# The second half of each token tile's residual sum is computed on VectorE instead of GpSimd

## The chip, the cores and the metric

The kernel runs on the 8 cores of one Trainium2 chip, one batch element per core, with no exchange between the cores. The metric is the device time in microseconds of the slowest core, the median of several runs. Engines are named as in the profile: PE is TensorE, DVE is VectorE, ACT is ScalarE, POOL is GpSimd, SP is SyncE (here it only issues DMAs).

## The reference

Two layers work on 2048 latent tokens and 256 context tokens of width 1024 per core. What matters here is the shape of a layer (l runs over both, the context is updated in layer 0 only):

```
h = rms_norm(x, g_pre_mix[l]) * (1 + sc1) + sh1
y = token_mixer(h, hc, ...)            # attention, two convolution groups, output projection
x = x + gt1 * rms_norm(y, g_post_mix[l])
h = rms_norm(x, g_pre_ffn[l]) * (1 + sc2) + sh2
x = x + gt2 * rms_norm(conv_ffn(h, w_up[l], w_ffn_dw[l], w_down[l]), g_post_ffn[l])
```

The change touches the outer sum of the two lines that begin with `x = x +`. It is run twice per layer for every tile of 128 tokens.

## The kernel before

**Tiles.** The tokens are 18 tiles of 128 (16 latent, 2 context). The residual stream x is held in float32 in DRAM and comes into one of three buffers XT (128 x 1024) when a tile needs it. A tile has a running number u; its buffer is XT[u % 3]. The second layer drops the context tiles, so 18 + 18 + 16 + 16 = 68 tiles pass through the residual sum in one run.

**Stages of a layer.** First the input projection (PE reads the transposed activations HT). Then the mixer: attention scores, exponentials and values, a 31-tap convolution on PE, a 3-tap one on DVE, and behind them the tail. The tail takes groups of four tiles: group norm, output projection (`wo`, two halves of 512 columns in the PSUM banks 2 and 3), the residual sum, the norm for the FFN, eight transposes and the copies into HT (`ht` on ACT, `hd` on DVE). Then the FFN in two halves of tokens: the up projection (22 blocks of two channel tiles; each PSUM segment is read three times, by `tap0` on ACT and `tap1` and `tap2` on DVE; `silu` is on ACT and the product `gt` on POOL), and the down projection (`down`, 22 matmuls for each half of 512 columns, about 9.5 us per tile). The last tiles of the mixer's tail lie beside the first blocks of the up projection.

**What happens to one tile's y.** `psq` (ACT, two halves) squares y and sums it. `pss` and `pms` (DVE, one column each) join the halves. `prs` (POOL) takes the power -1/2. `post` (DVE, two halves of 512 columns) computes y * rstd * gate from PSUM into TMP[t1] and with that frees the PSUM bank. `res` (POOL, two halves) adds TMP[t1] to XT. Then `x_out` (a DMA from SP) stores the tile, and, where a norm follows, `sq` (ACT), `ms` (DVE), `rstd` (POOL) and `xn` (DVE) make the normalised tile XN for the transposes.

**Order of the work.** Every engine runs its instructions in the order in which they were written, with waits on semaphores. That order is written by a planner, `stage_order` (line 169): each piece of work is a chain that yields the engine it needs next and the events it waits for, and `weave` always takes the chain that can start first by the planner's own clock. `step(kind, (engine, cost, event))` books a cost on that clock. `spawn(chain, TR)` gives a chain a head start of 0.1 us in this choice. `hold` and `take` say which earlier event frees a buffer: TMP[t1] is freed by `res` of the same half. The planner's costs decide only the order; the times on the chip are what they are. Both halves of `res` are booked on POOL at 1.35 us, one after the other.

**Lines.** In the profile the instructions of helpers have the helper's line: PE matmuls L980, transposes L998, ACT activations L1148, DVE tensor_tensor L1296, DVE scalar_tensor_tensor L1304 (`post` is the form TMP<-psf,STAT,GB; the taps are the forms BIG<-psf,VEC,BIG), POOL powers L1509, POOL `res` L1574, POOL `gt` L1598. `sq` reads XT and waits for the event named by `src`, which is the second half of `res`.

Of the kernel before, what the change touches and what calls it, by code (L numbers as in the profile page):

```python
# [145 lines left out]
def act(n):  # L146
    return 0.07 + n / 1200
# [6 lines left out]
TR = -0.1  # L154
# [7 lines left out]
def stage_order():  # L162
# [20 lines left out]
    def step(kind, *spent, **p):  # L183


        order.append((kind, p))
        t = at[0]
        for engine, us, event, *landing in spent:
            t = max(t, now[engine])
            now[engine] = t = t + us  # L190
            if landing:
                wire[0] = t = max(t + 2.0, wire[0]) + landing[0]
            else:
                t += LAG[engine]
            done[event] = t
# [419 lines left out]
    def post(l, u, i, w, yb, final, y, t1, normed):  # L615
        for hf in range(2):
            yield "ACT", [y[hf], hold("tmp", t1[hf]), ("gb", l, w)]
            step("psq", ("ACT", act(512) + 0.15, ("psq", u, hf)), u=u, hf=hf, yb=yb, y=y[hf], t1=t1[hf], t_free=take("tmp", t1[hf], "res", u, hf))
        yield "DVE", [("psq", u, 1)]
        step("pss", ("DVE", 0.16, ("pss", u)), u=u)  # L620
        yield "DVE", [("pss", u)]
        step("pms", ("DVE", 0.16, ("pms", u)), u=u)
        yield "POOL", [("pms", u)]
        step("prs", ("POOL", 0.5, ("prs", u)), u=u)
        for hf in range(2):
            yield "DVE", [("prs", u)]
            step("post", ("DVE", 0.7, ("post", u, hf)), l=l, w=w, u=u, i=i, hf=hf, yb=yb, t1=t1[hf])
            posted[0] = ("post", u, hf)
            spawn(residual(u, hf, t1[hf]), TR)
        yield "SP", [("res", u, 1), ("res", u, 0)]  # L630
        slots[u % 3] = [("x_st%d" % (u % 3), u)] + ([("xn", u)] if normed else [])
        step("x_out", ("SP", 0.1, ("x_st%d" % (u % 3), u), 1.8), u=u, i=i, final=final)
        if not final:
            stored[i] = ("x_st%d" % (u % 3), u)

    def residual(u, hf, t1):
        yield "POOL", [("post", u, hf), ("res", u, 0) if hf else None]
        step("res", ("POOL", 1.35, ("res", u, hf)), u=u, hf=hf, t1=t1)

    def finish(l, u, i, w, yb, final, y, t1, t, gid):  # L640
        if gid is not None:
            spawn(norm(u, t, ("res", u, 1), gid), TR)
        yield from post(l, u, i, w, yb, final, y, t1, gid is not None)

    def tail(l, nT):
# [193 lines left out]
def emit(known):  # L839
# [20 lines left out]
    with st:  # L860
# [272 lines left out]
        def act_program(act):  # L1133
# [23 lines left out]
            def sq(u, t, src, xn_free):  # L1157
                free(xn_free)
                w.wait_ge(*after(*src))
                run(XN[:, t, :], XT[u % 3][:], AF.Square, accum=stat(4 * t)).then_inc(*mark("sq", u))  # L1160

            def ht(gid, k, f, tiles, which):
# [125 lines left out]
        def dve_program(dve):  # L1288
# [177 lines left out]
            def post(l, w, u, i, hf, yb, t1):  # L1466
# [4 lines left out]
                stt(TMP[t1][:, :], psf[yb + hf][:, :], stat(sc + 3), GB[:, r, hf * 512:(hf + 1) * 512],  # L1471
                    ALU.mult, ALU.mult).then_inc(*mark("post", u, hf))

            wait = w.wait_ge

            def tap1(l, half, p, gv, si, seg, f, ct, **_):
# [7 lines left out]
            def tap2(l, half, p, gv, si, seg, f, ct, ur, c_free, **_):  # L1484
# [6 lines left out]
                if right == 0:  # L1491
# [4 lines left out]
            w.wait_ge(*after("const"))  # L1496
            through({"modc": modc, "ab": ab, "ms": ms, "xn": xn, "nln": nln, "diag": diag, "rotm0": rotm0, "rotm1": rotm1, "uc": uc, "pp": pp,
                     "hb": hb_, "mu": mu, "cen": cen, "nrm": nrm, "aff": aff, "zc": zc, "hd": hd, "gsq": gsq, "gmul": gmul, "short3": short3, "shortz": shortz,
                     "za": za, "pss": pss, "pms": pms, "post": post, "tap1": tap1, "tap2": tap2})

        def pool_program(pool):
            w = Waiter(pool)
# [101 lines left out]
        def sp_program(sp):  # L1604
# [32 lines left out]
                sp.dma_start(out=XT[s][:], in_=src).then_inc(*landed("x_ld%d" % s, u))  # L1637

            def x_out(u, i, final):
                w.wait_ge(*after("res", u, 1))  # L1640
                dst = d_out if final else d_xs
                sp.dma_start(out=dst[i * 128:(i + 1) * 128, :], in_=XT[u % 3][:]).then_inc(*landed("x_st%d" % (u % 3), u))
                if final:
                    outs.append(u)
# [149 lines left out]
```

## Time and profile before

| What | Value |
|---|---|
| Median of 3 runs | 2064.53 us (2063.34 to 2066.08) |
| The profiled execution: time | 2083.83 us |
| The profiled execution: span of its slowest core | 2082.3 us (all cores 2059.3 to 2082.3) |
| PE, DVE, ACT, POOL busy | 87%, 53%, 47%, 30% of the span |
| Mean granted TensorE clock of that core | 0.944 of full speed |
| `res` on POOL | 136 instructions, 176.7 us busy, 1318 ns each |
| `post` on DVE | 136 instructions, 95.8 us busy, 746 ns each |

The times of rows are microseconds from the start of the slowest core's span. A group of instructions is given as line, engine, operation, what it writes and reads, how many, busy time, mean duration, idle time of its engine just before it and who ended that. In the chain that ended last, the span is followed back from its last instruction, at each step to what released it.

### The profile page before, as it was taken

To read this page: it belongs to the slowest core of one execution; us is meant where nothing else is said; L and a number is where in the kernel's file an instruction comes from. 1 tells how busy PE (TensorE), PEld (TensorE's weight loads), DVE (VectorE), ACT (ScalarE), POOL (GpSimd) and SP (SyncE) were. 2 spreads that over 40 slices of the span, in tenths; PEclk is the share of its full clock that TensorE was granted. 3 is DMA by queue.
4 is the path that set the end of the run, shared out by engine and by line. 5 is a ranking of instruction groups with operands and counts; after the bars stand their busy time and mean duration, and the time that the engine had idled before them with its cause. 6 is when DMAs were issued, how large, how long until landed. Compare 5 with 4: busy or idle time off the path is not lost.

```text
span 2082.3 us, 34566 instructions; the slowest of 8 cores (2059.3 to 2082.3 us)
## 1 busy us (share of the span) xinstructions
PE 1817.1 (87%) x11290; PEld 922.1 (44%) x11290; DVE 1108.3 (53%) x2206; ACT 987.3 (47%) x1783; POOL 617.8 (30%) x598
## 2 busy tenths in 40 slices
PE   1598995898778999999999589988889799999997
PEld 1253442443434554455544244434434455445543
DVE  2214152565567883289942313456647688228841
ACT  2533453676554553355542322567775455125531
POOL 1113121333233333333323202112334233334332
PEclk9898997998889999999999789999989999999998
DMA  9657368535449533243423854032223943326521
GB/s 176 144 92 145 62 61 93 133 101 132 97 128 160 92 62 83 90 94 70 71 53 102 60 103 71 11 64 79 82 84 101 180 80 54 92 91 122 83 56 75
DMA packets 57070, 194.12 MB, mean 93 GB/s; under 512 B 14144, under 2 KB 14528, under 8 KB 54848
## 3 DMA queue, kind: packets, MB, share of 16 engines
q0 software_dynamic: 25056, 106.05, 32.7%
q1 hardware_dynamic: 31840, 85.87, 13.4%
q8 instruction: 95, 1.56, 0.3%
q14 instruction: 79, 0.65, 0.1%
HBM read 262.25 MB, written 35.68 MB: 143 GB/s over the span
## 4 chain that ended last, share of the span: by engine, by line
PE 66%; DMA 10%; DVE 7%; ACT 6%; issue 5%; another core or an unknown queue 3%; POOL 2%; DVEq 0%; POOLq 0%; ACTq 0%; SPq 0%
PE psf L980 65%; DVE BIG L1304 5%; DMA BIG<-wada 3%; DMA BIG<-wup 3%; ACT BIG L1148 3%; DMA BIG<-win 2%; ACT TMP L1148 1%; ACT HT L1148 1%; PE psf L998 1%; POOL STAT L1509 1%; DMA BIG<-wout 1%; DVE TMP L1304 1%; ACT XN L1148 1%; DMA XT<-x 0%
## 5 line engine op out<-in xcount | busy, mean ns | idle before, releaser
L980 PE MATMUL psf<-HT,BIG 128*128 128x386 bf16 (+5 forms) x4960 | 910.2, 345 | 60.7 <-DMA BIG<-win 24.5
L980 PE MATMUL psf<-BIG 128*128 128x512 bf16 (+9 forms) x3590 | 735.4, 371 | 75.9 <-ACT BIG L1148 29.6
L980 PEld LDWEIGHTS psf<-HT,BIG 128*128 128x128 bf16 x4960 | 487.4, 99 | 470.2 <-issue 95.4
L1304 DVE SCALAR_TENSOR_TENSOR BIG<-psf,VEC,BIG 128x448 f32<-128x448 f32 (+5 forms) x968 | 573.1, 625 | 98.5 <-ACT BIG L1148 69.8
L980 PEld LDWEIGHTS psf<-BIG 128*128 128x128 bf16 (+2 forms) x3590 | 303.4, 101 | 483.3 <-issue 207.9
L1148 ACT ACTIVATE BIG<-psf,VEC 128x384 f32<-128x384 f32 (+2 forms) x484 | 282.5, 587 | 280.7 <-PE psf L980 275.5
L1148 ACT ACTIVATE TMP<-psf 128x512 f32<-128x512 f32 (+1 forms) x156 | 92.0, 590 | 385.3 <-PE psf L980 382.8
L1148 ACT ACTIVATE BIG<-psf 128x512 bf16<-128x512 f32 (+2 forms) x362 | 197.9, 585 | 132.6 <-PE psf L980 131.6
L1598 POOL TENSOR_TENSOR BIG<-BIG 128x1152 bf16<-128x1152 bf16 (+1 forms) x88 | 197.0, 2239 | 165.6 <-DVE BIG L1304 165.6
L1509 POOL TENSOR_TENSOR STAT<-STAT,NHALF 128x1 f32<-128x1 f32 x138 | 88.4, 644 | 530.5 <-DVE STAT L1301 520.6
L1574 POOL TENSOR_TENSOR XT<-XT,TMP 128x512 f32<-128x512 f32 x136 | 176.7, 1318 | 67.1 <-DVE TMP L1304 67.0
L1296 DVE TENSOR_TENSOR STAT<-STAT 128x1 f32<-128x1 f32 x68 | 11.9, 175 | 265.2 <-ACT TMP L1148 265.2
L1148 ACT ACTIVATE BIG<-BIG 128x1152 bf16<-128x1152 bf16 (+3 forms) x124 | 120.1, 968 | 22.8 <-DVE BIG L1304 20.6
L1585 POOL DMA_DIRECT2D BIG<-wup x88 | 51.7, 588 | 253.5 <-PE psf L980 243.6
L1304 DVE SCALAR_TENSOR_TENSOR TMP<-psf,STAT,GB 128x512 f32<-128x512 f32 x136 | 95.8, 746 | 41.6 <-POOL STAT L1509 37.5
L1148 ACT ACTIVATE HT<-psf,AB 128x512 bf16<-128x512 bf16 (+1 forms) x116 | 82.4, 740 | 65.4 <-DVE AB L1317 32.7
L998 PE MATMUL psf<-IDENT,XN 128*128 128x128 bf16 x560 | 57.5, 237 | 40.7 <-ACT HT L1148 22.1
L1148 ACT ACTIVATE XN<-XT 128x1024 bf16<-128x1024 f32 x70 | 73.4, 1050 | 24.6 <-POOL XT L1574 7.3
L1550 POOL DMA_DIRECT2D BIG<-win x32 | 18.0, 564 | 194.4 <-PE psf L980 188.2
L1301 DVE TENSOR_SCALAR STAT<-STAT 128x1 f32<-128x1 f32 x138 | 20.9, 152 | 102.7 <-ACT XN L1148 95.6
L980 PE MATMUL psf<-BIG,ONESB 128*64 128x512 bf16 (+3 forms) x496 | 74.1, 322 | 0.0
L980 PE MATMUL psf<-CCB,BIG 128*128 128x2 bf16 x768 | 25.8, 164 | 52.1 <-DMA BIG<-wada 45.3
(78 smaller groups left out, 1012.9 us busy)
## 6 DMA issues: line engine op xcount, KB each, us to landing
BIG<-wup POOLq DMA_DIRECT2D x88, 512.0 KB, 5.7
xs_scratch<-XT SPq DMA_DIRECT2D x52, 512.0 KB, 2.6
XT<-xs_scratch SPq DMA_DIRECT2D x51, 512.0 KB, 3.7
BIG<-wada POOLq DMA_DIRECT2D x40, 512.0 KB, 7.5
XT<-x SPq DMA_DIRECT2D x32, 512.0 KB, 5.9
BIG<-win POOLq DMA_DIRECT2D x32, 512.0 KB, 6.3
BIG<-wdn POOLq DMA_DIRECT2D x4, 2816.0 KB, 25.9
out<-XT SPq DMA_DIRECT2D x16, 512.0 KB, 2.6
```

Source lines behind the costliest of these rows:

```text
L980: return pe.matmul(out, lhsT, rhs, start=start, stop=stop, skip_group_check=True)
L998: i = pe.transpose(psb[f][:, t * 128:(t + 1) * 128], XN[:, t, k * 128:(k + 1) * 128], IDENT[:])
L1148: return act.activation(out=out, in_=in_, func=func, **kw)
L1296: return dve.tensor_tensor(out=out, in0=in0, in1=in1, op=op)
L1301: return dve.tensor_scalar(out=out, in0=in0, scalar1=s1, scalar2=s2, op0=op0, op1=op1)
L1304: return dve.scalar_tensor_tensor(out=out, in0=in0, scalar=s, in1=in1, op0=op0, op1=op1)
L1509: return pool.tensor_tensor(out=out, in0=in_, in1=NHALF[:, 0:1], op=ALU.pow)
L1550: pool.dma_start(out=WIN[buf][:, :, :], in_=wv).then_inc(*landed("win%d" % buf, l, half, bi))
L1574: pool.tensor_tensor(out=x, in0=x, in1=TMP[t1][:, :], op=ALU.add).then_inc(*mark("res", u, hf))
L1585: pool.dma_start(out=WUP[p % 3][:, :, :], in_=wuv).then_inc(*landed("wup%d" % (p % 3), l, half, p))
L1598: pool.tensor_tensor(out=GT[:, p, 0:width], in0=CROW[ub][:, 0:width], in1=CROW[ub + 1][:, 0:width], op=ALU.mult).then_inc(*mark("gt", l, h ...
```

## The change

The first half of the residual sum stays on POOL (`res`). The second half becomes a new instruction `resd` on DVE, with the same operands and the same size, booked in the planner at the same 1.35 us. Whoever waited for the second `res` now waits for `resd`, and where the whole tile is needed (`sq`, `x_out`) for `res` of the first half too. The second half no longer waits for the first in the planner. TMP of the second half is freed by `resd`.

```diff
-            step("psq", ..., t_free=take("tmp", t1[hf], "res", u, hf))
+            step("psq", ..., t_free=take("tmp", t1[hf], ("res", "resd")[hf], u, hf))
...
-        yield "SP", [("res", u, 1), ("res", u, 0)]
+        yield "SP", [("resd", u, 1), ("res", u, 0)]
...
     def residual(u, hf, t1):
-        yield "POOL", [("post", u, hf), ("res", u, 0) if hf else None]
-        step("res", ("POOL", 1.35, ("res", u, hf)), u=u, hf=hf, t1=t1)
+        engine, name = (("POOL", "res"), ("DVE", "resd"))[hf]
+        yield engine, [("post", u, hf)]
+        step(name, (engine, 1.35, (name, u, hf)), u=u, hf=hf, t1=t1)
...
-            spawn(norm(u, t, ("res", u, 1), gid), TR)
+            spawn(norm(u, t, ("resd", u, 1), gid), TR)
...
                 w.wait_ge(*after(*src))
+                if src[0] == "resd":
+                    w.wait_ge(*after("res", u, 0))
...
+            def resd(u, hf, t1):
+                wait(*after("x_ld%d" % (u % 3), u))
+                wait(*after("post", u, hf))
+                x = XT[u % 3][:, hf * 512:(hf + 1) * 512]
+                tt(x, x, TMP[t1][:, :], ALU.add).then_inc(*mark("resd", u, hf))
...
             def x_out(u, i, final):
-                w.wait_ge(*after("res", u, 1))
+                w.wait_ge(*after("res", u, 0))
+                w.wait_ge(*after("resd", u, 1))
```

## Rows read from the trace of the kernel before

**Rows 1.** The page: the span, and the engines' busy time.
```profile
span 2082.3 us, 34566 instructions; the slowest of 8 cores (2059.3 to 2082.3 us)
PE 1817.1 (87%) x11290; PEld 922.1 (44%) x11290; DVE 1108.3 (53%) x2206; ACT 987.3 (47%) x1783; POOL 617.8 (30%) x598
```
**Rows 2.** The page: the chain that ended last, by engine.
```profile
PE 66%; DMA 10%; DVE 7%; ACT 6%; issue 5%; another core or an unknown queue 3%; POOL 2%; DVEq 0%; POOLq 0%; ACTq 0%; SPq 0%
```
**Rows 3.** Busy time by stretch: column names, mixers, start of up, an up half, down.
```profile
core 5: us, PE busy (x) PEld busy (x) DVE busy (x) ACT busy (x) POOL busy (x), PEclk, DMA share, GB/s
355.00:596.00 241.00, 196.15 (x1563) 94.12 (x1564) 140.95 (x283) 150.96 (x307) 77.84 (x85) 0.88 0.48 117
1406.00:1577.00 171.00, 145.13 (x998) 65.17 (x997) 99.92 (x175) 119.37 (x237) 48.27 (x47) 0.92 0.23 76
1577.00:1605.00 28.00, 27.81 (x155) 14.79 (x153) 23.41 (x45) 18.43 (x35) 18.10 (x18) 1.00 0.38 103
1870.00:2003.00 133.00, 132.98 (x693) 67.65 (x692) 119.25 (x219) 73.04 (x108) 52.45 (x42) 1.00 0.51 92
811.00:886.00 75.00, 72.48 (x351) 33.43 (x350) 19.07 (x43) 23.10 (x50) 25.91 (x29) 0.98 0.25 94
```
**Rows 4.** Instructions of line L1574 (`res`): durations, and who waited for it.
```profile
L1574 POOL TENSOR_TENSOR XT<-XT,TMP x136: 1254/1267/1719, 355.3 to 2071.6; 128x512 f32<-128x512 f32 x136
  ACT XN L1148: 7.3, 9
```
**Rows 5.** Timeline of the last tile, DVE, POOL and the store's issue.
```profile
2069.53 1.41 DVE L1304 SCALAR_TENSOR_TENSOR TMP<-psf,STAT,GB 128x512 f32<-128x512 f32 x2 [0.80 <-POOL STAT L1509]
2070.42 2.48 POOL L1574 TENSOR_TENSOR XT<-XT,TMP 128x512 f32<-128x512 f32 x2 [1.00 <-DVE TMP L1304]
2072.97 0.33 SPq L1642 DMA_DIRECT2D out<-XT  x1
```
**Rows 6.** Timeline in the first mixer: DVE, then POOL of the same microseconds.
```profile
363.26 0.68 DVE L1296 TENSOR_TENSOR TMP<-TMP 128x512 f32<-128x512 f32 x1
364.45 1.41 DVE L1304 SCALAR_TENSOR_TENSOR TMP<-psf,STAT,GB 128x512 f32<-128x512 f32 x2 [0.51 <-POOL STAT L1509]
365.78 1.39 DVE L1296 TENSOR_TENSOR TMP<-TMP 128x512 f32<-128x512 f32 x1
367.17 2.54 DVE L1304 SCALAR_TENSOR_TENSOR BIG<-BIG,VEC 128x512 f32<-128x512 bf16 x2
365.36 2.94 POOL L1574 TENSOR_TENSOR XT<-XT,TMP 128x512 f32<-128x512 f32 x2 [0.46 <-DVE TMP L1304]
```
**Rows 7.** Groups by shape: DVE tensor_tensor with both inputs in SBUF, float32.
```profile
L1296 DVE TENSOR_TENSOR TMP<-TMP 128x512 f32<-128x512 f32 x32 | 29.7, 959 | 3.3 <-ACT TMP L1148 2.8
```
**Rows 8.** Timeline before the FFN of layer 0: DVE, POOL, DVE, PE.
```profile
586.98 1.40 DVE L1304 SCALAR_TENSOR_TENSOR TMP<-psf,STAT,GB 128x512 f32<-128x512 f32 x2
587.87 2.48 POOL L1574 TENSOR_TENSOR XT<-XT,TMP 128x512 f32<-128x512 f32 x2 [1.98 <-DVE TMP L1304]
589.30 1.80 DVE L1296 TENSOR_TENSOR TMP<-BIG 128x256 bf16<-128x256 bf16 x4 [0.92 <-POOL XT L1574]
572.56 2.67 POOL L1574 TENSOR_TENSOR XT<-XT,TMP 128x512 f32<-128x512 f32 x2 [1.01 <-DVE TMP L1304]
574.03 0.53 DVE L1301 TENSOR_SCALAR HT<-psf,AB 128x512 bf16<-128x512 bf16 x1
574.71 0.58 PE L998 MATMUL psf<-IDENT,XN 128*128 128x128 bf16 x4 [0.88 <-DVE HT L1301]
```
**Rows 9.** The chain in 1868 to 2003 us, by line; then DVE's timeline at its start.
```profile
by line: DVE BIG L1304 59.4%; ACT BIG L1148 19.8%; issue 13.6%; DVE BIG L1492 5.1%; DVEq L71 1.7%; ACTq L71 0.3%; DVE TMP L1304 0.3%
...
1868.45 1.40 DVE L1304 SCALAR_TENSOR_TENSOR TMP<-psf,STAT,GB 128x512 f32<-128x512 f32 x2
1869.76 1.86 DVE L1304 SCALAR_TENSOR_TENSOR BIG<-psf,VEC,BIG 128x448 bf16<-128x448 f32 x3
```
**Rows 10.** Who waited for whom, all of the span: us, times, longest.
```profile
PE psf L980 <- DMA BIG<-win: 24.5, 2, 20.3
...
PE psf L980 <- DVE TMP L1296: 12.9, 9, 5.6
...
PE psf L980 <- DVE BIG L1304: 10.7, 6, 3.4
...
PE psf L980 <- DVE TMP L1304: 6.4, 7, 1.5
```

More of the change, by code:

```diff
@@ L617, in post @@
             yield "ACT", [y[hf], hold("tmp", t1[hf]), ("gb", l, w)]
-            step("psq", ("ACT", act(512) + 0.15, ("psq", u, hf)), u=u, hf=hf, yb=yb, y=y[hf], t1=t1[hf], t_free=take("tmp", t1[hf], "res", u, hf))
+            step("psq", ("ACT", act(512) + 0.15, ("psq", u, hf)), u=u, hf=hf, yb=yb, y=y[hf], t1=t1[hf], t_free=take("tmp", t1[hf], ("res", "resd")[hf], u, hf))
         yield "DVE", [("psq", u, 1)]
@@ L1498, in dve_program @@
                      "hb": hb_, "mu": mu, "cen": cen, "nrm": nrm, "aff": aff, "zc": zc, "hd": hd, "gsq": gsq, "gmul": gmul, "short3": short3, "shortz": shortz,
-                     "za": za, "pss": pss, "pms": pms, "post": post, "tap1": tap1, "tap2": tap2})
+                     "za": za, "pss": pss, "pms": pms, "post": post, "resd": resd, "tap1": tap1, "tap2": tap2})
         def pool_program(pool):
```

## The prediction

> **What bounds the kernel now.** I read the page first: PE is busy 1817.1 of 2082.3 us, DVE 1108.3, POOL 617.8 [rows 1]. POOL has room and DVE is only half used, so the averages decide nothing. The chain that ended last lies on PE for 66%, on DVE for 7% and on POOL for only 2%, some 42 us [rows 2]. That 2% is all that POOL could give back, and it holds the powers as well as `res`. Then I read busy time by stretch, because a tile passes `res` in three kinds of surroundings [rows 3]. Beside the down projection (811 to 886 us) DVE is busy 19.07 of 75 us and PE 72.48: PE alone sets the pace. In the two mixers DVE is busy 140.95 of 241 and 99.92 of 171 us, both 58%, and PE 81% and 85%: no engine is full, what counts is the wait that happens to end last. In the up projection (1870 to 2003 us) PE is busy all the time and DVE 119.25 of 133 us, and the chain runs through DVE there, 59.4% of it on the taps [rows 9]: two engines at their limit.
>
> **What one tile pays and gets.** The last tile shows the sequence undisturbed [rows 5]. `post` starts at 2069.53, its two halves end at 2070.94. `res` starts at 2070.42; the pair takes 2.48, so x is whole at 2072.90, and the store is issued at 2072.97. After the change POOL's half ends at about 2071.69 (2070.42 plus one median `res` of 1.267, [rows 4]). `resd` can start at 2070.94. The trace of before has no `resd`; the nearest row is a DVE tensor_tensor of the same size and type with both inputs in SBUF. It takes 0.68 when POOL adds nothing [rows 6], and 0.959 in the mean of 32 [rows 7].
>
> The difference is the point. At 365.78 such an instruction begins while POOL's first `res` (from 365.36) runs, and takes 1.39. POOL's first half ends at about 365.36 + 1.27 = 366.63; 1.39 - 0.68 = 0.71 of waiting puts DVE's true start at 366.49, so DVE did nothing until POOL was through. POOL's pair in turn grew from 2.48 to 2.94, and the next DVE instructions with two SBUF inputs took 2.54 for two [rows 6]. `post`, which reads one input from PSUM, stays at 1.41 for the pair in all of these rows. So the two engines take turns on such operands. `resd` is always issued while POOL's half of the same tile runs: it waits 2071.69 - 2070.94 = 0.75 and works 0.68, and ends at 2072.37. x is whole 0.53 us earlier (take 0.5), not 1.2 as it would be if both ran at full speed side by side (2072.90 - 2071.69). DVE is held for 1.43 us per tile, or for 0.68 where the planner puts another instruction between `post` and `resd`. Over 68 tiles that is 46 to 97 us more on DVE, and 68 x 1.3 = 88 us less on POOL.
>
> The Trainium skill states this as a rule (SBUF — State Buffer, "Who interferes with whom"): a VectorE instruction with two SBUF inputs and a GpSimd instruction that reads SBUF lock each other out for a whole instruction. By that rule the trace agrees (1.39 against 0.68), and the end gains 0.5; by a mere sharing of bandwidth it would gain up to 1.2. Another page (Perfetto Trace Analysis, "Optimizing Scalar/DVE Operations") warns that moving work between just these two might not help, which speaks against the change.
>
> **Where it lands.** Each term is for the path that sets the end.
> - The last tile of all: -0.5 (bounds -0.5 and -1.2, as above).
> - The tile at 587 us. Four DVE squares need both TMP buffers; they stand at 589.30, wait 0.92 for `res`, and the last two wait for the second half at 590.35 [rows 8]. After it `resd` ends at 587.87 + 1.27 + 0.68 = 589.8 and the squares follow: -0.5 (0 to -0.9).
> - Other tiles that are normed. ACT waited for `res` 9 times, 7.3 us in all [rows 4]; 9 x 0.5 = 4.5 is the most that comes off. In the mixers PE mostly has scores and convolutions to go on with, so I take a quarter: -1.1 (0 to -4.5).
> - The tile at 572 us. POOL's pair starts at 572.56, and DVE's `hd` at 574.03 frees the bank for the transposes at 574.71, for which PE waits 0.88 [rows 8]. `resd` would run from 573.83 to 574.5, then the instruction that stands before `hd`: `hd` comes 0.9 later: +0.9 (0 if the planner puts `hd` first).
> - The starts of the second up halves, at 890 and 1869 us, with a pattern that repeats: `post` stands among the taps, 1868.45 then three taps from 1869.76 without a gap [rows 9]. `resd` puts 0.68 to 1.43 before taps that free a bank; four banks in turn cover a part. +0.7 each, +1.4 (0 to 2.9). The slack of DVE in that stretch, 133 - 119.25 = 13.75 us [rows 3], takes the backlog up later.
> - The start of the first up half of layer 1, 1577 to 1605 us, four tiles. They add 4 x 0.68 to 4 x 1.43, 2.7 to 5.7 us, against 28 - 23.41 = 4.6 idle on DVE [rows 3]: +0.5 (0 to 1.1). Layer 0's two tiles beside its first up blocks find more room: 0.
> - The other 26 tiles of the mixers. Against the 1.43 stands a relief: where two DVE instructions with SBUF inputs follow `post`, they wait for one POOL half and no longer for two (2.54 for two instead of 1.4, [rows 6]). The first then ends 0.7 later and the second about 0.5 earlier; instructions on PSUM only lose. I take 0. Bounds: a quarter of the tiles puts 1.43 on the path, +9, or a quarter gets 0.5 back, -3.
> - The 31 other tiles beside the down projection: 0, since 1.43 fits in the 9.5 us of a tile with DVE 25% busy. If that cover were gone they would cost 31 x 0.68 = 21.
> - Queues: `resd` waits on DVE for the load of x as well. No wait of `res` was ended by that load in the trace, so 0. SP's store waits for both halves and goes 0.5 earlier. POOL's weight loads behind `res` get free 1.3 earlier, but wait for PE: 0.
>
> Sum: -0.5 - 0.5 - 1.1 + 0.9 + 1.4 + 0.5 = +0.7 us. It is made against the profiled execution, 2083.83 us, which is 19 us above the median of 2064.53; a difference of this size carries over as it is: 2065.2 us.
>
> **Rivals.**
> 1. *Faster: x that is ready sooner shortens every group.* For it: 34 tiles of the mixers feed sq, norm and transposes, and the relief on DVE is real [rows 6, 7]. Against: ACT waited for `res` only 9 times [rows 4]. Price: nine groups of transposes, each 0.5 earlier, -4.5; the end -0.5; -0.5 at 587 us: -5.5, so 2059 us.
> 2. *Slower: DVE's queue is held behind a wait for POOL.* In-order DVE frees PSUM banks (`hd`, the attention product, taps). For it: PE waited for DVE 9 + 6 + 7 times in three groups alone, 30 us in all [rows 10], and with `resd` at its head DVE stands still for 0.75 us with such work behind. Against: the relief. It decides from the point where more than one mixer tile in ten puts its 1.43 on the path (2.6 x 1.43 + 0.7 = 4.4). Price: a fifth of 26 tiles, 5 x 1.43 = 7.2, on top of +0.7: +7.9, less 0.5 for each of two tiles that get relief: +7, so 2072 us.
> 3. *The order itself shifts.* The planner books 1.35 on DVE and frees POOL, so every engine's order may change after the first tile. PE waits up to 20.3 us for one load of w_in [rows 10]; a store or load that moves before or behind such a transfer gives, at half of that, -10 or +10 us: 2055 or 2075.
> 4. *No turn-taking for `resd`*: the two halves really run side by side. Then a tile gains 1.2 instead of 0.5 at the end and at 587 us, -1.4 together, and the +1.4 at the two starts halves, -0.7: 0.7 - 1.4 - 0.7 = -1.4, so 2063 us, still within the bound below.
>
> **How the numbers follow.** About 0.2%, 4.1 us, is what a measurement of this kernel can tell from no change. The forecast (with rival 4 inside it) has a chance of 0.42, rival 1 has 0.25, rival 2 has 0.25, rival 3 has 0.08, half on each side. The forecast's own range is 2061 to 2069. Rivals 1 and 2 lie not far outside the bound, so 0.03 of each counts as no change; of the forecast 0.38 does, and 0.02 lies on each side. Faster: 0.02 + 0.22 + 0.04 = 0.28. Same: 0.38 + 0.03 + 0.03 = 0.44. Slower: 0.02 + 0.22 + 0.04 = 0.28. The range takes in both rivals and leaves out rival 3's ends: 2057 to 2074.
>
> **What would show it.** On the changed page: 68 tensor_tensor XT<-XT,TMP on POOL and 68 on DVE; the DVE ones between 0.68 and 1.5, with a median near 1.4 if the engines take turns, near 0.7 if not; DVE's busy time up by 46 to 97 us, POOL's down by about 88. In the last tile the store is issued about 3.0 us after `post` starts, instead of 3.44. At 587 us the squares' wait is gone. The forecast is wrong if PE's idle time in the mixers changes by more than 4 us, or if PE shows waits for DVE of over 1 us in the up halves; rival 2 would show in waits of PE for DVE whose DVE instruction follows a `resd`, rival 3 in a changed landing time of the w_in loads.

## The result: slower, and the profile after

The changed kernel takes 2092.57 us (median of 4 runs, lowest 2090.47), the kernel before on the same chip 2063.94 us. The ratio is 1.0138 with a 95% interval of 1.0116 to 1.016: 1.4% slower, some 28 us. The prediction was 2065.2 us with a range to 2074, so it was wrong. In some executions the cores of one half of the chip run at a lower granted clock and the whole takes some per cent longer, so times are compared without these executions, and where a chip gave few others the traces decide.

The profiled execution took 2091.35 us, close to its median. The profile of before, in contrast, was 19 us above its own. I therefore had the kernel before profiled once more ("fresh before" from here on; an execution of 2066.37 us), and all traces are compared with that one.

The page of the changed kernel, rows that answer to [rows 1, 2]: the span, the busy time by engine, PE's busy tenths and granted clock in 40 slices of 52 us, the chain that ended last, and the groups of the two halves of the sum.

```profile
span 2089.8 us, 34739 instructions; the slowest of 8 cores (2074.0 to 2089.8 us)
PE 1806.6 (86%) x11290; PEld 920.8 (44%) x11290; DVE 1151.7 (55%) x2274; ACT 987.0 (47%) x1783; POOL 526.8 (25%) x530
...
PE   1598995888478999999999769988988899999997
...
PEclk9898998999689999999999879999999999999999
...
PE 66%; DMA 13%; DVE 7%; ACT 7%; issue 5%; POOL 1%; DVEq 0%; ACTq 0%; POOLq 0%; SPq 0%
...
L1583 POOL TENSOR_TENSOR XT<-XT,TMP 128x512 f32<-128x512 f32 x68 | 86.2, 1267 | 63.2 <-DVE TMP L1307 62.8
...
L1299 DVE TENSOR_TENSOR XT<-XT,TMP 128x512 f32<-128x512 f32 x68 | 71.6, 1052 | 4.3
```

The page of the fresh before, the same lines.

```profile
span 2064.2 us, 34566 instructions; the slowest of 8 cores (2049.1 to 2064.8 us)
...
PE 1810.2 (88%) x11290; PEld 921.6 (45%) x11290; DVE 1106.3 (54%) x2206; ACT 986.6 (48%) x1783; POOL 617.5 (30%) x598
...
PE   1698995998688999999999589998889899999997
...
PEclk9899997899889999999999789999999999999998
```

By busy time the change did what it says: 68 instructions on each engine, POOL down by 91 us (526.8 against 617.5), DVE up by 45 (1151.7 against 1106.3). PE's busy time is as before. The largest difference in the digits is at one place: the slices 9 to 12 (418 to 627 us) read 8, 8, 4, 7 after and 9, 8, 6, 8 before, and the clock reads 6 in the eleventh, where it was 8. That is in the mixer of layer 0 and just behind it.

I cut every core's trace at the `post` of certain tiles (tile 0 is the first to leave layer 0's mixer) and took the median over the eight cores. All numbers are microseconds; medians of parts need not add up to that of the span.

| Kernel (label) | start to tile 0 | tiles 0-4 | 4-8 | 8-12 | 12-17 | layer 0's mixer, 0-17 | layer 1's mixer, 36-51 | last post to the end | span |
|---|---|---|---|---|---|---|---|---|---|
| fresh before | 345.1 | 84.0 | 47.5 | 62.7 | 57.3 | 251.2 | 197.5 | 12.8 | 2055.9 |
| after | 343.9 | 65.1 | 82.4 | 80.7 | 50.3 | 278.5 | 201.5 | 11.5 | 2082.6 |
| e1_again | 345.6 | 83.5 | 46.6 | 63.6 | 57.7 | 249.0 | 199.8 | 11.5 | 2057.3 |
| e2_new_order_pool | 343.7 | 65.0 | 81.7 | 81.1 | 49.6 | 278.9 | 200.0 | 12.8 | 2085.4 |
| e4_booked_13 | 344.2 | 65.2 | 108.2 | 42.8 | 53.4 | 271.1 | 201.1 | 11.5 | 2088.1 |
| e5_pool_14 | 344.4 | 72.6 | 61.8 | 85.6 | 52.7 | 272.9 | 197.9 | 12.8 | 2077.5 |
| e6_conf_norm_first | 353.4 | 45.6 | 81.4 | 60.1 | 55.6 | 242.3 | 210.2 | 11.5 | 2072.3 |
| e7_again | 343.9 | 84.0 | 46.6 | 63.5 | 57.8 | 251.9 | 198.4 | 9.3 | 2054.5 |
| e8_no_pool_half | 344.7 | 82.8 | 46.5 | 62.6 | 55.7 | 248.2 | 197.5 | 10.4 | 2048.0 |
| e9_both_on_dve | 345.5 | 81.0 | 46.5 | 63.0 | 58.0 | 248.7 | 200.1 | 9.3 | 2056.0 |

The change costs 27.3 us in layer 0's mixer and 4.0 in layer 1's, and gains 1.2 at the end (11.55 against 12.76); the other stretches, some of which hold the waits for weights, differ by at most 2.3 us each. The first group of four tiles comes out *sooner* (65.1 against 84.0) and the next two much later (163.1 against 110.2).

**What happens there.** Busy time by stretch of the changed kernel, cut at these tiles, and last the worst 40 us of it (columns: stretch, its length, busy time of PE, PEld, DVE, ACT, POOL, granted clock, DMA share, GB/s):

```profile
344.00:409.00 65.00, 56.40 (x482) 27.56 (x481) 38.47 (x79) 44.91 (x89) 13.65 (x18) 0.97 0.51 107
409.00:492.00 83.00, 72.31 (x645) 34.40 (x643) 40.42 (x82) 55.55 (x111) 15.66 (x22) 0.94 0.54 109
492.00:572.00 80.00, 50.20 (x386) 25.80 (x382) 41.26 (x93) 41.02 (x82) 14.31 (x19) 0.74 0.54 106
572.00:622.00 50.00, 32.44 (x139) 14.73 (x140) 28.79 (x61) 19.81 (x45) 12.49 (x14) 0.80 0.23 85
...
520.00:560.00 40.00, 18.56 (x144) 11.11 (x144) 20.82 (x52) 16.81 (x29) 2.22 (x4) 0.60 0.47 88
```

The same view of the fresh before:

```profile
346.00:430.00 84.00, 73.77 (x647) 35.54 (x646) 46.64 (x89) 58.14 (x114) 21.68 (x24) 0.92 0.49 101
430.00:478.00 48.00, 44.77 (x335) 20.89 (x333) 32.64 (x58) 34.26 (x71) 18.58 (x19) 1.00 0.47 122
478.00:540.00 62.00, 51.54 (x452) 26.09 (x450) 35.37 (x73) 42.17 (x86) 20.71 (x23) 0.86 0.58 128
540.00:597.00 57.00, 35.66 (x228) 17.80 (x228) 32.71 (x78) 25.31 (x59) 20.25 (x23) 0.82 0.42 108
```

PE does the same work in both (1652 and 1662 matmul records). After, it is busy 211.4 of 278 us and idle for 66.7; before, 205.7 of 251 and idle for 45.3. So of the 27 us, 21.4 are more idle time and 5.6 are matmuls that ran longer at a lower granted clock. DVE is busy for *half* of the bad stretch only (20.82 of 40 us): it is not an engine that ran full. PE's waits in the mixer of the changed kernel (waiting tile and line, releaser: us in total, times, longest):

```profile
PE psf L981 <- ACT TMP L1149: 14.3, 9, 5.4
PE psf L981 <- DVE TMP L1307: 12.2, 6, 4.3
```

and those of the fresh before:

```profile
PE psf L980 <- DVE TMP L1304: 3.1, 4, 1.3
...
PE psf L980 <- ACT TMP L1148: 2.6, 4, 0.9
```

These two grew by 14.3 + 12.2 - 3.1 - 2.6 = 20.8 us, nearly as much as the idle time did (21.4); the other kinds of wait rise and fall by small amounts that nearly cancel. And PE's own timeline of the changed kernel shows what they are (start, duration, instruction, in brackets the idle time before it and its releaser):

```profile
530.66 1.06 PE L981 MATMUL psf<-TMPB,ONESB 128*128 128x512 bf16 x2
534.96 1.01 PE L981 MATMUL psf<-TMPB,ONESB 128*128 128x512 bf16 x2 [3.23 <-ACT TMP L1149]
540.08 1.01 PE L981 MATMUL psf<-TMPB,ONESB 128*128 128x512 bf16 x2 [4.11 <-ACT TMPB L1149]
545.33 0.74 PE L981 MATMUL psf<-TMPB,ONESB 128*128 128x256 bf16 x2 [4.24 <-DVE TMPB L1299]
551.43 5.55 PE L981 MATMUL psf<-BIG 128*128 128x256 bf16 x31 [5.37 <-ACT TMP L1149]
557.70 2.57 PE L981 MATMUL psf<-BIG 128*128 128x256 bf16 x22 [0.71 <-ACT TMP L1149]
```

These are, in turn, the group sums of the fourth token group (T = 3), the mean and the variance of the norm behind its convolution, the group sums of the context group (T = 4), and that group's convolution. Between two of them a chain runs through DVE and ACT, and PE waits 3.2 to 5.4 us for it. One of the four waits has a share that is not the chain's. ACT's queue holds the preparation of the next layer's sinks (a small attention input, ESC), which the planner writes as soon as attention is done, and ACT stands still for its load just ahead of the instruction that frees the mean's PSUM bank (timeline of ACT):

```profile
533.87 0.21 ACT L1149 ACTIVATE ESC<-ESC 128x8 f32<-128x8 f32 x1 [3.53 <-DMA ESC<-sink]
534.01 0.69 ACT L1149 ACTIVATE TMP<-psf,EPSC 128x512 f32<-128x512 f32 x1
```

The group sums had ended at 531.72, so without this load ACT could have gone on some 2.3 us earlier (an estimate, 534.01 - 531.72): two thirds of the 3.23 us in front of the mean. In the changed kernel ACT waits for this load in all eight cores, 4.0 us in the median; in the fresh before 0.8 us. It is a second thing that the early end of attention uncovers, and the same order is behind it.

The orders in which PE's steps are written explain the bare links. Around the mean, in the kernel before (scores and values are the attention steps, `tr` is a transpose, `ada_mm` belongs to the next layer's modulation):

```
mean T=3 | tr | score | tr | pv | score | ada_mm | pv | score | var T=3 | score | pv | ada_mm | score | pv | wo | wo | score | pv | ada_mm | score | pv | conv T=4 ...
```

and in the changed one:

```
gmm T=3 | gmm T=3 | mean T=3 | var T=3 | gmm T=4 | gmm T=4 | conv T=4 (all eight steps) | gmm T=3 | gmm T=3 | mean T=4 | wo | wo | var T=4 ...
```

Nothing stands between the links of the chain any more. The last two rows of PE's timeline show the clock as well (granted 0.50 of full speed from 530 to 555 us, 1.00 from 557.7 us on): the same matmul takes 5.55 / 31 = 179 ns on average right after the idle time and 2.57 / 22 = 117 ns six microseconds later.

**Why the order is another.** I compared the orders that the planner writes for both kernels. Leaving out the second halves themselves, 187 of PE's 1492 steps stand elsewhere, 189 of DVE's 1946, 180 of ACT's 1568, 25 of POOL's 510 and 5 of SP's 165. By the planner's clock x is now whole 2.05 us after the first `post` instead of 2.70 (0.70 + 1.35 instead of 1.35 + 1.35), POOL is freer and DVE fuller. Once one choice of `weave` falls otherwise, the later ones start from another state. What came of it here: the first groups' tail runs sooner (tiles 0-4 pass in 65 us instead of 84), attention is used up early, and the chains of T = 3 and T = 4 are left bare at the end.

### The profile page after: what moved, and what is told of

It reads as the page before. It is cut to its first block, busy times and chain, and to the rows that moved or that the text cites. A ratio compares the mean times of both kernels' runs of the same rounds, so it can differ in the third digit from the quotient of the medians.

```text
span 2089.8 us, 34739 instructions; the slowest of 8 cores (2074.0 to 2089.8 us)
## 1 busy us (share of the span) xinstructions
PE 1806.6 (86%) x11290; PEld 920.8 (44%) x11290; DVE 1151.7 (55%) x2274; ACT 987.0 (47%) x1783; POOL 526.8 (25%) x530
## 4 chain that ended last, share of the span: by engine, by line
PE 66%; DMA 13%; DVE 7%; ACT 7%; issue 5%; POOL 1%; DVEq 0%; ACTq 0%; POOLq 0%; SPq 0%
PE psf L981 65%; DVE BIG L1307 5%; DMA BIG<-wup 4%; DMA BIG<-wada 4%; ACT BIG L1149 3%; DMA BIG<-wout 2%; DMA BIG<-win 2%; ACT TMP L1149 2%; ACT HT L1149 1%; PE psf L999 1%; POOL STAT L1518 1%; DVE TMP L1307 1%; ACT XN L1149 1%; DMA XT<-x 0%; DVE BIG L1501 0%
## 5 line engine op out<-in xcount | busy, mean ns | idle before, releaser
L1607 POOL TENSOR_TENSOR BIG<-BIG 128x1152 bf16<-128x1152 bf16 (+1 forms) x88 | 197.9, 2249 | 171.1 <-DVE BIG L1307 170.3
L1299 DVE TENSOR_TENSOR STAT<-STAT 128x1 f32<-128x1 f32 x68 | 10.8, 159 | 249.5 <-ACT TMP L1149 249.4
L1583 POOL TENSOR_TENSOR XT<-XT,TMP 128x512 f32<-128x512 f32 x68 | 86.2, 1267 | 63.2 <-DVE TMP L1307 62.8
L999 PE MATMUL psf<-IDENT,XN 128*128 128x128 bf16 x560 | 59.0, 242 | 39.9 <-ACT HT L1149 19.4
L1299 DVE TENSOR_TENSOR XT<-XT,TMP 128x512 f32<-128x512 f32 x68 | 71.6, 1052 | 4.3
L1303 DVE TENSOR_SCALAR XN<-XT,STAT 128x1024 bf16<-128x1024 f32 x70 | 54.7, 784 | 23.7 <-POOL STAT L1518 23.0
```

The lines of the kernel that those rows point to most:

```text
L999: i = pe.transpose(psb[f][:, t * 128:(t + 1) * 128], XN[:, t, k * 128:(k + 1) * 128], IDENT[:])
L1299: return dve.tensor_tensor(out=out, in0=in0, in1=in1, op=op)
L1303: return dve.tensor_scalar(out=out, in0=in0, scalar1=s1, scalar2=None, op0=op0)
L1583: pool.tensor_tensor(out=x, in0=x, in1=TMP[t1][:, :], op=ALU.add).then_inc(*mark("res", u, hf))
L1607: pool.tensor_tensor(out=GT[:, p, 0:width], in0=CROW[ub][:, 0:width], in1=CROW[ub + 1][:, 0:width], op=ALU.mult).then_inc(*mark("gt", l, h ...
```

## The experiments

The runs a_again, e1_old_order, e2_new_order_pool and e4_booked_13 share a chip on which times scatter widely, those of the kernel before too (median 2105.67 us, lowest 2079.6); their traces decide more than their times. Of these the old order was measured again on another chip. e1_again, e5_pool_14, e6_conf_norm_first and e7_last_on_dve share that second chip, where the kernel before ran between 2060.54 and 2087.5 us in the executions that enter the ratios, so ratios from there may come out too low; lowest times are given beside them.

**The changed kernel once more.** No edit.

> The changed kernel once more, unaltered, beside the kernel before on one chip. The comparison on record has it 1.4% slower, the two profiled executions only 0.36% (2091.4 against 2083.8 us). If the 1.4% is real on one chip, the ratio comes out at 1.012 to 1.016; if part of it was a difference between chips, at 1.003 to 1.006.

Measured: 2180.97 us in the median of four, lowest 2091.2, and no ratio; layer 0's mixer takes 279.5 us. The stretch repeats. Whether the 1.4% is the same on one chip, which the run was made for, stays without an answer from times.

**The old order with the sum on DVE** (twice). The planner books the second half on POOL behind the first, as before, but the instruction runs on DVE. No step of any engine stands elsewhere than before.

```diff
-        engine, name = (("POOL", "res"), ("DVE", "resd"))[hf]
-        yield engine, [("post", u, hf)]
-        step(name, (engine, 1.35, (name, u, hf)), u=u, hf=hf, t1=t1)
+        name = ("res", "resd")[hf]
+        yield "POOL", [("post", u, hf), ("res", u, 0) if hf else None]
+        step(name, ("POOL", 1.35, (name, u, hf)), u=u, hf=hf, t1=t1)
```

> The second half of the sum runs on VectorE, but the planner books it on GpSimd as before, so every engine's order is that of the kernel before, with resd where the second res stood. Theory ORDER (the loss comes from the order that the planner writes once it books the sum on VectorE): at most 3 us from the kernel before, ratio 0.999 to 1.002. Theory OCCUPANCY (resd holds VectorE's queue, waiting for GpSimd, and that work is late): the loss of the changed kernel stays, ratio like that of a_again.

> resd on VectorE in the order of the kernel before, once more, since the first comparison had an interval of 2%. In its trace layer 0's mixer (from the first post to that of the last tile) took 250.4 us against 253.5 before, and the stretch from the last post to the end 11.5 against 12.8. Theory ORDER with a small gain of the move itself: ratio 0.997 to 1.000. Theory OCCUPANCY: over 1.001.

Measured: first 2085.79 us, ratio 0.9894 (0.9791 to 0.9997); again 2065.3 us against 2077.94 (lowest 2060.65 and 2060.54), ratio 0.9973 (0.9944 to 1.0003). Layer 0's mixer takes 250.4 and 249.0 us. With the order held, the whole edit to the engines costs nothing that can be measured. The 28 us are gone. A gain isn't shown either: the second interval holds 1, and the lowest times are equal.

**The new order with the sum on POOL.** The other half of the same cut: the order of the changed kernel, with the second half executed by POOL at its place.

```diff
-            def resd(u, hf, t1):                # in DVE's list
-                wait(...)
+            def resd(u, hf, t1):                # in POOL's list
+                w.wait_ge(...)
...
+                pool.tensor_tensor(out=x, in0=x, in1=TMP[t1][:, :], op=ALU.add).then_inc(*mark("resd", u, hf))
```

> The order of the changed kernel on every engine, but the second half of the sum is executed by GpSimd, as in the kernel before. Theory ORDER: ratio like that of a_again (within 0.3%), and the tiles of layer 0's mixer pass at the times of the changed kernel: the fifth tile some 30 us earlier than before, the thirteenth some 20 us later. Theory OCCUPANCY: ratio 0.998 to 1.002.

Measured: the ratio, 1.0025 (0.9933 to 1.0116), is too wide to decide. The trace does: 65.0, 81.7, 81.1 and 49.6 us for the four parts of layer 0's mixer, within 0.7 of the changed kernel in each. No sum runs on DVE here, and the loss is there. The lowest times on that chip agree: 2094.36 us here, 2091.2 for the changed kernel, 2079.6 for the kernel before and 2067.57 for the old order with the sum on DVE.

**Booked at 1.30 on DVE.** The changed kernel with 0.05 us less on the planner's clock for `resd`.

```diff
-        step(name, (engine, 1.35, (name, u, hf)), u=u, hf=hf, t1=t1)
+        step(name, (engine, (1.35, 1.3)[hf], (name, u, hf)), u=u, hf=hf, t1=t1)
```

> The changed kernel with resd booked at 1.30 us instead of 1.35 in the planner; nothing else. The planner then puts the context tile's convolution of layer 0 ahead of the last attention steps (it begins 49 steps of PE before the FFN instead of 30). Theory ORDER: the time moves by several us either way, and if the late convolution is what costs, layer 0's mixer ends some 10 us earlier than in the changed kernel. Theory OCCUPANCY: the time is that of a_again within 2 us, since resd itself is the same.

Measured: no ratio (four runs, lowest 2110.75 us); 271.1 us for layer 0's mixer, 7.4 less than in the changed kernel where some 10 were expected, and again another shape (108.2 and 42.8 us for tiles 4-8 and 8-12). With this number most of the loss is still there; other numbers were not run.

**The kernel before, booked at 1.40 on POOL.** Not one instruction differs from before, only a number in the planner.

```diff
-        step("res", ("POOL", 1.35, ("res", u, hf)), u=u, hf=hf, t1=t1)
+        step("res", ("POOL", 1.4, ("res", u, hf)), u=u, hf=hf, t1=t1)
```

> The kernel before with one number changed: the planner books each half of the sum at 1.40 us instead of 1.35; both halves stay on GpSimd. The order that comes out has the context tile's convolution of layer 0 behind the last attention step (8 attention steps are left there before, none here and none in the changed kernel), and 7 attention steps left at the mean of the third group's norm (21 before, 0 in the changed kernel). Theory BARE TAIL (the loss comes where the attention's matmuls run out before the norm chains of the last groups): layer 0's mixer 8 to 20 us longer than before, ratio 1.004 to 1.010, without any change of the instructions. Theory OCCUPANCY: ratio 1.000.

Measured: 2091.16 us (lowest 2084.23) against 2077.94 (2060.54), ratio 1.008 (1.0044 to 1.0116). It moves 117 of PE's steps and costs 21.7 us in layer 0's mixer, a little more than the 8 to 20 expected. The same two kinds of wait have grown there as in the changed kernel, and a wait for weights with them (7.2 us, where the fresh before has 0.4):

```profile
PE psf L980 <- DVE TMP L1304: 11.1, 4, 3.8
PE psf L980 <- ACT TMP L1148: 8.2, 9, 2.1
PE psf L980 <- DMA BIG<-wada: 7.2, 3, 3.4
```

So the order alone, with both halves on POOL, costs a large part of what the change did: 21.7 of 27.3 us in this stretch, 23.7 by the lowest times, and 16.6 of 28 by the ratio, whose interval allows 9 to 24.

**The convolution's norm first.** The changed kernel, with a head start in the planner for the chain that was left bare.

```diff
-            spawn(conf_norm(l, T))
+            spawn(conf_norm(l, T), -0.3)
```

> The changed kernel, but the planner gives the convolution group's norm chain a head start of 0.3 us. resd stays booked and run on VectorE. 31 attention steps are then left at the mean of the third group's norm and 20 at the context tile's convolution (0 and 0 in the changed kernel, 21 and 8 before). Theory BARE TAIL: layer 0's mixer is 15 us or more shorter than in the changed kernel (under 264 us against 279). Theory OCCUPANCY: it stays within 4 us of the changed kernel.

Measured: 2078.84 us (lowest 2075.3), ratio 1.0037 (0.9997 to 1.0076). Layer 0's mixer falls to 242.3 us, 9 below the kernel before, but its first tile comes 8 us later (353.4), so part of this is work moved ahead of the cut. Counted from the start, tile 17's `post` comes at 595.5 us, at 594.4 in the fresh before and at 622.9 in the changed kernel: the loss of layer 0 is won back and nothing beyond it. Layer 1's mixer, which has the same code, grows to 210.2; there PE waits 19.4 us for what ACT writes into BIG, against 11.9 in the fresh before, so another chain is late. The head start moves 314 of PE's steps against the kernel before, more than the change does (187), so the run supports the cause in layer 0 without isolating it, and the cure isn't one for both layers. In the written order, the number of attention steps (scores and values) that PE still has ahead of it when it comes to the mean of the norm behind the convolution of T = 3 is, for layer 0, 31 in this kernel, 21 in the one before, 7 with the 1.40, 3 with the 1.30 and 0 in the changed one; layer 0's mixers are 242, 251, 273, 271 and 278 us. The 7 and the 3 are out of step by 2 us, and no run changed this count alone, so it fits rather than proves. In layer 1 it does not even fit: the counts are 44 before, 47 in the changed kernel and 59 here, and the mixers 197.5, 201.5 and 210.2 us. Attention never runs out before that norm there, so layer 1's 4.0 us have another cause, which stays open.

**The last tile's halves both on DVE** (twice). The old order with the second halves on DVE, and in the last tile the first half too.

```diff
+            def res_last(u, hf, t1):            # in DVE's list; POOL leaves this tile out
+                if u == last_u:
+                    ...
+                    tt(x, x, TMP[t1][:, :], ALU.add).then_inc(*mark("resl", u, hf))
```

> e1 with both halves of the very last tile's sum on VectorE. In the traces the span does not end with the last store but with GpSimd's closing drain, some 9.2 us after GpSimd's last sum ends: 12.8 us after the last post starts in the kernel before, 11.5 in the changed one. If that drain sets the end, the stretch shrinks to about 9.2 us, as GpSimd's last work is then the power that ends 0.1 us ahead of post. If the last store sets it, it grows by about 0.6 us, since VectorE does both halves one after the other.

> The old order, second halves on VectorE, and of the last tile both halves: the version that came out fastest so far (0.9946, 0.9917 to 0.9975). Two terms are expected of it: 3.5 us from the closing stretch (12.8 to 9.3 us from the last post to the end of the span, in every core) and nothing from the rest. So 2060 us against 2064, ratio 0.998. If the rest gives something as well, as the first run suggests, the ratio stays at or below 0.996. If both are only the spread of the chip, the interval covers 1.000 again.

Measured: ratio 0.9946 (0.9917 to 0.9975), then on another chip 0.9989 (0.9978 to 1.0), 2061.98 us against 2064.65. The trace has 9.3 us from the last post to the end in every core, 3.5 less than before, and nothing else that differs by more than a stretch does from run to run (251.9 and 248.5 us for layer 0's mixer in the two). 3.5 us of 2064 would be 0.9983: the second interval holds it, the first lies below, and no row explains more. The lowest times differ by 2.9 and 2.1 us in the two, so the excess of the first is likely the scatter of the kernel before on that chip. With the whole sum computed this version has the lowest ratio in both of its comparisons, 0.1 to 0.5% under the kernel before; the second interval just touches 1.

**POOL's half left out.** The old order with the second half on DVE; of the first half only a write of one column is left on POOL, so the sum of the first half is missing in x.

```diff
-                pool.tensor_tensor(out=x, in0=x, in1=TMP[t1][:, :], op=ALU.add).then_inc(*mark("res", u, hf))
+                pool.memset(NHALF[:, 7:8], -0.5).then_inc(*mark("res", u, hf))
```

> The old order with the second half on VectorE, and the first half of the sum left out: GpSimd runs a write of one column in its place (so x lacks the first half's sum). Turn-taking: with GpSimd's instruction gone VectorE's sum never waits, all 68 of them take 0.68 to 0.70 us, where they took 1.02 in the median and up to 1.20. Rival, the duration is VectorE's own under load (DMA or ScalarE traffic on the same memory): the median stays above 0.9. The closing wait: if the end of the span is set by GpSimd's closing drain counted from its last large instruction, the time from the last post to the end falls from 11.5 to about 9.3 us as in the run with the last tile on VectorE.

Measured: 2056.19 us in one run. The durations of DVE's sum (shortest, median, longest in ns), here:

```profile
L1299 DVE TENSOR_TENSOR XT<-XT,TMP x68: 677/692/694, 347.8 to 2045.7; 128x512 f32<-128x512 f32 x68
```

with POOL's half, the old order again:

```profile
L1299 DVE TENSOR_TENSOR XT<-XT,TMP x68: 676/1024/1204, 348.9 to 2059.5; 128x512 f32<-128x512 f32 x68
```

With POOL's half gone none of the 68 waits, while DMA, ACT and PE go on as ever: the turn-taking is shown. The Trainium skill (SBUF — State Buffer, "Who interferes with whom") states that a VectorE instruction with two SBUF inputs contends with a GpSimd instruction that reads SBUF, and that the shared port pair is an exclusive lock. By that rule, the trace agrees: 692 ns alone, up to 1204 beside POOL. My expectation for the end was not met: 10.4 us, not 9.3. The reason is in the section on the hardware.

**Both halves on DVE.** The old order; POOL has no part of the sum.

```diff
+            def res(u, hf, t1):                 # moved from POOL's list into DVE's
+                wait(...)
+                tt(x, x, TMP[t1][:, :], ALU.add).then_inc(*mark("res", u, hf))
```

> The old order, and both halves of every sum on VectorE, GpSimd has none. This prices VectorE's occupancy: 136 instructions of about 0.68 us, 93 us on VectorE instead of 68 of 1.02 (69 us), and no wait for GpSimd. Theory (order was the cause, occupancy is harmless): 2050 to 2066 us, ratio 0.993 to 1.001, because each pair takes 1.3 to 1.4 us, no longer than the wait plus the work did. Rival (a VectorE queue with more in it holds up PSUM banks): over 2070 us, ratio above 1.003, with waits of PE for VectorE in the up halves and the mixers.

Measured: 2066.84 us against 2064.65, ratio 1.0003 (0.9986 to 1.0021). The page's first rows of this kernel and the group of the sum by shape:

```profile
PE 1796.4 (87%) x11164; PEld 920.0 (45%) x11290; DVE 1153.2 (56%) x2342; ACT 985.2 (48%) x1783; POOL 440.9 (21%) x462
...
L1299 DVE TENSOR_TENSOR XT<-XT,TMP 128x512 f32<-128x512 f32 x136 | 89.9, 681 | 0.1
```

DVE is busy as long with 136 halves (1153.2) as the changed kernel's is with 68 (1151.7). The sums themselves take 89.9 us; the rest of DVE is down to 1153.2 - 89.9 = 1063.3, from 1106.3 before. So some 43 us of what the page of before calls DVE's work was waiting for POOL's `res`; the run without POOL's half gives 36 (1116.8 - 46.8 = 1070.0). The closing stretch is 3.5 shorter, and yet the time is that of before, so some 4 us are lost elsewhere (the interval allows 0 to 8). They show at the taps; PE's wait for them from 1550 to 2060 us here:

```profile
PE psf L981 <- DVE BIG L1307: 9.8, 4, 3.4
```

and in the fresh before:

```profile
PE psf L980 <- DVE BIG L1304: 6.0, 3, 3.4
```

These are the slowest cores. Over the whole span the eight cores agree: PE waits for the taps 10.8 us in the median before, 12.4 with `resd` in the old order, 12.2 with POOL's half left out, and 15.0 here. So the rival of a held-up DVE exists: in these waits it is 1.6 us for 68 halves, too little to see in the time, and about 4 us for 136.

## Why the prediction was wrong, step by step

The step that failed is the one that stood behind all terms: the sum went through the instructions of before at their old places. That the order shifts was rival 3, with a chance of 0.08 and a price of 10 us either way. Both were too small, and its place was wrong. I priced it as a transfer of w_in that moves by half of its 20.3 us [rows 10]; none of the runs shows that (PE's wait for w_in is 14.8 to 23.2 us before and 15.6 to 25.4 us after, over the cores). What shifted was how far attention lasts as cover for the chains of the convolution's norm. It is the term "the other 26 tiles of the mixers", taken as 0 with bounds of -3 and +9; it measured +27.3 in layer 0 and +4.0 in layer 1, where the run with the old order, which has `resd` alone, shows -2.2 and +2.3. The mark I had set for rival 3, other landing times of w_in, would have missed it; the other mark, PE's idle time in the mixers changing by more than 4 us, found it (+21.4 in layer 0).

The direct terms can be read from the run with the old order, where each tile has its counterpart in the fresh before:

- *All direct terms, +0.7 us.* Measured 0.9973 of before, which is -5.6 us with an interval from -11.6 to +0.6, while the lowest times are equal. No loss, and no gain that is shown; +0.7 lies at the edge.
- *Turn-taking, `resd` 0.68 to 1.5, median near 1.4.* Right in kind (shown by leaving POOL's half out), too high in size: the instruction takes 0.68 to 1.20, with few exceptions, where 1.43 was taken as the longer of the two. The medians (1.193 in the changed kernel, 1.024 in the old order) say less, since the durations fall into two groups. In the old order `resd` stands right behind `post` in 34 of the 68 tiles, and another instruction stands between in the other 34, so about half take 1.2 and half 0.68.
- *The last tile, x whole 0.5 earlier.* x is whole 2.70 us after `post` started, against 3.37: 0.67 earlier. The store goes 2.79 after, against 3.44 [rows 5] and 3.0 forecast. But the end does not hang on x at all: it came 1.2 earlier, which is more than the -0.5 of the sum (below).

Timeline of the last tile in the changed kernel, which answers to [rows 5]:

```profile
2078.26 1.41 DVE L1307 SCALAR_TENSOR_TENSOR TMP<-psf,STAT,GB 128x512 f32<-128x512 f32 x2 [0.80 <-POOL STAT L1518]
2079.16 1.26 POOL L1583 TENSOR_TENSOR XT<-XT,TMP 128x512 f32<-128x512 f32 x1 [1.00 <-DVE TMP L1307]
2079.77 1.19 DVE L1299 TENSOR_TENSOR XT<-XT,TMP 128x512 f32<-128x512 f32 x1
2081.05 0.33 SPq L1652 DMA_DIRECT2D out<-XT  x1
```

POOL's half ends at 2080.42, `resd` at 2080.96: 0.54 later, where 0.68 was taken.

- *The tile at 587, -0.5, and the one at 572, +0.9.* With the old order, PE's four matmuls behind the squares, which answer to [rows 8]:

```profile
577.33 0.89 DVE L1299 TENSOR_TENSOR TMP<-BIG 128x256 bf16<-128x256 bf16 x4
...
577.76 1.01 PE L981 MATMUL psf<-TMP,ONESB 128*128 128x256 bf16 x4 [5.03 <-DVE TMP L1299]
...
562.39 0.58 PE L999 MATMUL psf<-IDENT,XN 128*128 128x128 bf16 x4 [1.48 <-DVE HT L1304]
```

  The `post` of the first tile starts at 574.71, so the matmuls follow 3.05 us later; in the fresh before it is 576.87 - 573.20 = 3.67. That is -0.62. The transposes come 562.39 - 558.75 = 3.64 after their `post`, in the fresh before 560.88 - 557.84 = 3.04: +0.60, for +0.9. Both right in kind, the second a third too large.
- *The starts of the second up halves, +1.4.* Layer 1's second up half takes 144.1 instead of 143.9 us in nearly every version with `resd` on DVE (144.3 with the convolution's norm first, 144.6 with both halves on DVE): +0.2, for +0.7. Layer 0's is hidden in the 1 to 2 us by which the waits for weights vary.
- *Other tiles that are normed, -1.1.* ACT's waits for the sum fall from 7.3 to 5.0 us; how much of that reaches the end can't be read apart from the rest. The same holds for the +0.5 at the start of layer 1's first up half.
- *Beside the down projection, 0.* Right: 76.8 us for the first eight tiles of layer 1's in all kernels.
- *DVE +46 to +97, POOL -88.* Measured +45, just under the range, and -91. The relief was real: outside `resd` DVE's busy time fell by 1106.3 - (1151.7 - 71.6) = 26 us.

Of the rivals, the first (faster) and the fourth (no turn-taking) are refuted by the time and by the run without POOL's half. The second, DVE's queue held, is not what cost the time: the run with the old order has it in full and is not slower. It is real but small, 1.6 us in PE's waits for the taps, and only with both halves on DVE do some 4 us show in the time. What stays open is whether the run with the old order is faster than before by more than the 1.2 us at the end; and why in layer 1's mixer the changed kernel loses 4.0 where the old order loses 2.3.

## What to carry to other kernels

Where a planner or scheduler in the kernel derives the order of all engines from booked times, an edit to one booking is an edit to every queue. Price the order apart from the instructions: first run the new instruction at its old place in the old order, and only then let the order move. And look in the profile for short chains that stand between fillers (here the sums of a norm, 4 us apart): once the fillers run out, as they did in layer 0, such a chain is paid in full while every engine looks half idle. Where they do not run out, as in layer 1, their number said nothing about the time.

## What the runs showed of the hardware

**POOL's last instruction sets the end.** In all eight cores of fourteen profiled executions of ten different kernels the span ends 9.39 us (9.38 to 9.39) after the end of POOL's last computing instruction, while SP, which waits for the last store, is through at 5.0 to 6.4 us after the last `post`. The last instructions of POOL in the run without its half and the last tile there (timeline):

```profile
2044.22 1.41 DVE L1307 SCALAR_TENSOR_TENSOR TMP<-psf,STAT,GB 128x512 f32<-128x512 f32 x2 [0.80 <-POOL STAT L1518]
2045.09 0.10 POOL L1583 MEMSET NHALF<- 128x1 f32 x1 [0.98 <-DVE TMP L1307]
2045.73 0.69 DVE L1299 TENSOR_TENSOR XT<-XT,TMP 128x512 f32<-128x512 f32 x1
```

and in the run with the last tile on DVE:

```profile
2051.25 1.41 DVE L1308 SCALAR_TENSOR_TENSOR TMP<-psf,STAT,GB 128x512 f32<-128x512 f32 x2 [0.79 <-POOL STAT L1526]
2052.58 1.28 DVE L1300 TENSOR_TENSOR XT<-XT,TMP 128x512 f32<-128x512 f32 x2
2053.94 0.33 SPq L1662 DMA_DIRECT2D out<-XT  x1
```

| Kernel | POOL's last instruction ends, after the last post's start | sum with 9.39 | end, after the last post's start |
|---|---|---|---|
| fresh before (both halves) | 3.37 | 12.76 | 12.8 |
| after, old order (one half) | 2.16 | 11.55 | 11.5 |
| POOL's half left out (one column written) | 0.97 | 10.36 | 10.4 |
| last tile on DVE (the power ahead of post) | -0.10 | 9.29 | 9.3 |

It doesn't matter how large that instruction is, only when it ends: the one column written, which waits for `post`, makes the end 1.07 us later than no instruction at all. The closing instruction of POOL that lasts this long isn't a busy row of the profile; in the chain of the fresh before it is the last piece, `POOLq L860`. My term for the end should have been POOL's 3.37 - 2.16 = 1.2 instead of x's 0.5, and moving the last tile's work off POOL is worth 3.5 us by itself.

**The granted clock falls with bare chains.** In the 40 us from 520 us on in the changed kernel PE is busy for 46% and the granted clock is 0.60 of full speed, between the two levels of 1.2 and 2.4 GHz; in the kernel before the third part of the mixer has 83% and 0.86. The 5.6 us that PE's same work takes longer come on top of the idle time, a quarter more of it.

**Waiting counts as busy.** Some 36 to 43 us of DVE's 1106 in the kernel before were waits for POOL inside instructions. The busy time of an engine that takes turns with another is an upper bound of its work.
